# Mixer of a streaming encoder step: five elementwise products moved to GpSimd, two decay levels copied by ScalarE, four levels on 96 columns, and a new order around top-k

## The chip, the cores and the metric

The program runs on the 8 cores of one Trainium2 chip at once. Every core has a tensor engine (TensorE, PE in the profile), a vector engine (VectorE, DVE), an engine for functions (ScalarE, ACT), a general engine (GpSimd, POOL) and a sync engine (SyncE, SP), which here only issues DMAs. The time is device microseconds of the slowest core, taken as the median of several runs.

## The reference, cut to what matters

One inference step of a small trunk. Two request groups (a prompt of 16 + 512 rows and a sample of 64 rows) go through a first SwiGLU FFN, a mixer, and then, on the 90 rows that are still needed, three more FFNs with a pooling mixer between them. Weights are fp32. The change is in the mixer, which runs two token mixers on one input projection:

```python
z = u @ w_in                                   # aq, af, ai, ag, bq, bk, bv, bqi, bki, bw
# A: gated recurrence, 4 heads of 128
log_f = logaddexp(log(lb), log1p(-lb) + log_sigmoid(af))
ka    = (1 - lb) * sigmoid(-af)
diff  = b[t] - b[s]                            # b = cumsum(log_f) in a chunk
att   = einsum('tk,sk,tsk->ts', silu(aq), ka, exp(diff))
o     = (qc * exp(b)) @ state + att @ va
state = exp(b_last) * state + (ka * exp(b_last - b)).T @ va
oa    = rms(o) * o_gain * sigmoid(ag)
# B: attention over the keys that an indexer chooses
score = sum_h relu(bqi_h @ ki.T) * bw_h        # not allowed: NEG_BIG
s     = where(key in top_k(score, 128), q @ k.T, NEG_BIG)
ob    = softmax(s) @ v
y     = concat(oa, ob) @ w_out
```

## The kernel before, in words

**Products.** An fp32 product is made of three products of shorter numbers. Weights are read in units of 128 x 2048 or 128 x 1664 fp32 values (1 MB and less), by DMAs that SP issues into a few buffers. ScalarE rounds a unit to its high part (`high_part`, L459), then VectorE or POOL subtracts this from the unit (`low_part`, L353), and TensorE multiplies high by high, high by the input's low part, and low by high. `low_on_pool` names the units whose low part POOL makes. The two buffers of high and low parts serve the units in turn, so a unit's high part waits until the unit two before it has been used. The units have one fixed order: FFN, then those of the input projection by the names of what they give (`U_AF`, `U_QI`, `U_BQ`, `U_KH`, `U_AQ`, `U_AF2`, `U_AG`, `U_AI`), the output projection (`U_OUT`, four units), the three FFNs (`U_FFN`).

**Order.** There is no scheduler: the order of each engine's instructions is that of the code of its block, and semaphores join the engines. An engine that waits holds all that is behind it.

**The mixer** takes from about 400 to 560 us of the span. In the order of time:
- VectorE subtracts low parts, makes the keys (normalised, turned by their position, added to the cache: L960 to L997, with the five products of L994 on the way; the last of it sets `k_done`), and adds up the scores of the indexer over four heads (L979, L981; `score_done`). L987 adds the mask of what is allowed.
- Top-k is 16 rounds on VectorE (`top_rounds`): MAX8 finds the eight largest of the 90 x 582 scores in each row (L929), MATCH_REPLACE overwrites them (L930). `ROUNDS` says how many rounds stand between the other work: two, then z of heads 2 and 3 (`z_out`, L866) and the low part of `U_AG + 1`; three, then the gates (`gates_sig`, L872, L873); five, then the gates' running sums (`gates_sum`); one, levels 0 and 1; five, then the decayed keys of heads 2 and 3 (`decayed_keys`, L902) and the output gain (L1021).
- The pair weights `att` of the last tile of 128 columns come level by level (`LEVELS`, 64 down to 1, and a diagonal). For level i POOL takes the differences of the running sums (`level_diff`, L1205, L1206), ScalarE their exponential (`level_exp`), VectorE multiplies keys and queries by it (`level`, L923, L924), TensorE multiplies them (`pairs`, L1439, into two banks in turn), and VectorE copies the entries of that level into `att` under a mask (`collect`, L909). So levels go round through four engines, with two buffers.
- After the last round VectorE puts the mask on the logits of a head (`masked`, L1028), ScalarE takes the exponential, VectorE divides by the sum (`probabilities`, L1035, L1036). TensorE turns the probabilities (L1494), ScalarE copies them out of the banks, TensorE multiplies them with the values (L1500). TensorE also turns the decayed keys (L1461), adds up the state up to slot 400 (L1480) and of the last tile (L1486). At L1509 to L1511 it begins with the output of mixer A; the output projection follows.

**Loads.** SP's queue issues the loads of the next stage in the program's order. Those of the first units of `U_FFN[0]` go to buffers that the mixer's data held before, and so wait for `level_done` (all levels collected), `og_done` (output gain), `kd_done` and others. The load of `U_OUT + 3` waits until the low part of `U_OUT` has been made.

## Time and profile before

| what | value |
|---|---|
| time of the runs | 904.42 us median (904.03 to 905.57, 3 runs) |
| profiled execution | 906.73 us, span 904.6 us (the slowest core; the eight go from 895.6 to 904.6) |
| TensorE busy | 866.3 us (96%) |
| VectorE busy | 550.7 us (61%) |
| ScalarE busy | 452.1 us (50%) |
| POOL busy | 46.1 us (5%) |
| moved by DMA | 165.40 MB |

The shares are means over the whole span, in which FFN stages (0 to 400 us and 560 to 905 us) and the mixer lie side by side. What a change in the mixer does is read from the mixer's part alone: from windows of the span, from the chain of work that ended last, and from the instructions in order of time. A time is that of one execution on one core, core 3.

### The profile page before, as it was taken

The page shows a single profiled execution, that of the slowest core. Times are in us where ns is not written, and L with a number is a line of the kernel's source. Part 1 is how long each engine was busy: PE and PEld are TensorE (multiplying, and loading weights), DVE is VectorE, ACT ScalarE, POOL GpSimd, SP SyncE. Part 2 cuts the span into 40 slices and gives each one's busy share as a digit, 9 for nine tenths or more (in the row PEclk, how much of TensorE's full clock was granted, in tenths as well). Part 3 has the DMA queues.
Part 4 walks back from the last instruction along what each step waited for, and adds up shares of the span by engine and source line. Part 5 has one row for each costly group of instructions (what it writes and reads, how often), then busy time and mean ns, then how long its engine had stood idle before and what let it go on. Part 6 is the DMA issues. An engine that isn't in the chain of part 4 may idle for free.

```text
span 904.6 us, 12709 instructions; the slowest of 8 cores (895.6 to 904.6 us)
## 1 busy us (share of the span) xinstructions
PE 866.3 (96%) x5370; PEld 737.0 (81%) x5370; DVE 550.7 (61%) x611; ACT 452.1 (50%) x491; POOL 46.1 (5%) x34
## 2 busy tenths in 40 slices
PE   7999999999999999999999788999999999899995
PEld 7999999999999999998778575666666666666663
DVE  4654444444433343245799986787768788578784
ACT  6434222222223122237959456766667666476662
POOL 0000000000000010010023212000020000200000
PEclk9999999999999999999999799888888888788898
DMA  8332222222222322338335429999999999969800
GB/s 256 124 99 90 94 93 93 94 93 94 65 65 96 96 68 95 103 117 251 126 123 169 145 75 321 342 345 342 334 343 343 345 338 333 345 230 322 290 1 13
DMA packets 26283, 165.40 MB, mean 183 GB/s; under 512 B 3693, under 2 KB 4589, under 8 KB 8948
## 3 DMA queue, kind: packets, MB, share of 16 engines
q1 hardware_dynamic: 25652, 163.55, 53.7%
q10 hardware_dynamic: 576, 1.05, 0.5%
q8 instruction: 42, 0.69, 0.3%
q14 instruction: 13, 0.11, 0.0%
HBM read 163.20 MB, written 1.39 MB: 182 GB/s over the span
## 4 chain that ended last, share of the span: by engine, by line
PE 86%; DVE 8%; ACT 3%; DMA 1%; issue 1%; SPq 0%; DVEq 0%; ACTq 0%
PE ps L1244 43%; PE ps L1263 26%; PE ps L1524 12%; DVE w_low L353 1%; DMA resid<-in_x 1%; DVE mixer L930 1%; DVE smalls L929 1%; PE ps L1552 1%; PE ps L1600 1%; DVE mixer L994 1%; ACT w_high L459 1%; PE ps L1461 1%; PE ps L1307 0%; PE ps L1500 0%; PE ps L1439 0%
## 5 line engine op out<-in xcount | busy, mean ns | idle before, releaser
L353 DVE TENSOR_TENSOR w_low<-raw,w_high 128x2048 fp32r<-128x2048 f32 (+3 forms) x72 | 152.0, 2116 | 78.7 <-ACT w_high L459 43.5
L459 ACT ACTIVATE w_high<-raw_more 128x2048 fp32r<-128x2048 f32 x78 | 149.7, 1920 | 78.3 <-PE ps L1263 30.5
L459 ACT ACTIVATE w_high<-raw 128x2048 fp32r<-128x2048 f32 (+3 forms) x76 | 133.4, 1758 | 107.3 <-PE ps L1244 59.6
L353 DVE TENSOR_TENSOR w_low<-raw_more,w_high 128x2048 fp32r<-128x2048 f32 x76 | 173.7, 2287 | 19.2 <-ACT w_high L459 18.1
L1244 PE MATMUL ps<-x_high,w_high 128*128 128x264 f32 x736 | 149.7, 285 | 0.2 <-ACT mixer L573 0.2
L1244 PE MATMUL ps<-x_low,w_high 128*128 128x264 f32 x736 | 149.4, 284 | 0.0
L1263 PE MATMUL ps<-w_high,tok_high 128*90 128x512 f32 x264 | 116.0, 440 | 0.7 <-DVE tok_low L1120 0.7
L1263 PE MATMUL ps<-w_high,tok_low 128*90 128x512 f32 x264 | 114.5, 434 | 0.0
L1244 PEld LDWEIGHTS ps<-x_low,w_high 128*128 128x128 f32 x736 | 114.4, 189 | 0.0
L1244 PEld LDWEIGHTS ps<-x_high,w_high 128*128 128x128 f32 x736 | 113.2, 188 | 0.4 <-ACT mixer L573 0.3
L1244 PE MATMUL ps<-x_high,w_low 128*128 128x264 f32 x768 | 97.7, 285 | 0.0
L1244 PEld LDWEIGHTS ps<-x_high,w_low 128*128 128x128 f32 x768 | 95.1, 188 | 0.1
L1263 PE MATMUL ps<-w_low,tok_high 128*90 128x512 f32 x264 | 80.8, 434 | 1.7 <-DVE w_low L353 1.7
L1244 PE MATMUL ps<-hid_low,w_high 128*128 128x264 f32 x352 | 71.6, 285 | 0.0
L1244 PE MATMUL ps<-hid_high,w_high 128*128 128x264 f32 x352 | 71.5, 284 | 0.0
L513 ACT ACTIVATE scratch<-scratch 128x528 f32<-128x528 f32 x22 | 14.2, 647 | 109.4 <-DVE scratch L817 109.4
L1263 PEld LDWEIGHTS ps<-w_low,tok_high 128*90 128x90 f32 x264 | 47.1, 180 | 24.9 <-DVE w_low L353 3.3
L1263 PEld LDWEIGHTS ps<-w_high,tok_high 128*90 128x90 f32 x264 | 47.2, 179 | 20.8 <-issue 1.3
L1263 PEld LDWEIGHTS ps<-w_high,tok_low 128*90 128x90 f32 x264 | 47.3, 179 | 19.7 <-issue 0.8
L817 DVE TENSOR_TENSOR scratch<-ps,scratch 128x528 f32<-128x528 f32 x22 | 15.6, 707 | 76.8 <-PE ps L1244 76.5
L1524 PE MATMUL ps<-w_high,hid_t_high 128*90 128x512 f32 x132 | 56.2, 426 | 0.0
L1524 PE MATMUL ps<-w_high,hid_t_low 128*90 128x512 f32 x132 | 55.9, 423 | 0.0
(263 smaller groups left out, 1100.9 us busy)
## 6 DMA issues: line engine op xcount, KB each, us to landing
raw_more<-in_w_up SPq DMA_DIRECT2D x52, 1024.0 KB, 18.1
raw<-in_w_up SPq DMA_DIRECT2D x35, 1024.0 KB, 5.2
raw_more<-in_w_dn SPq DMA_DIRECT2D x26, 1024.0 KB, 17.7
raw<-in_w_dn SPq DMA_DIRECT2D x16, 704.0 KB, 4.3
raw<-in_w_dn SPq DMA_DIRECT2D x7, 1024.0 KB, 17.6
raw<-in_w_out SPq DMA_DIRECT2D x4, 1024.0 KB, 5.4
tail<-in_pool_in SPq DMA_DIRECT2D x1, 2816.5 KB, 26.0
resid<-in_x SPq DMA_DIRECT2D x4, 528.0 KB, 11.4
```

The source lines that it names most:

```text
L353: ops.tensor_tensor(w_low[:, n % 2, 0:w], raw(n), w_high[:, n % 2, 0:w], ALU.subtract) \
L459: a.activation(w_high[:, n % 2, 0:unit_width(n)], raw(n), ACT.Copy).then_inc(high_done, 1)
L513: a.activation(work[:, 0], work[:, 0], ACT.Silu).then_inc(s["silu_done"], 1)
L817: v.tensor_tensor(split(work[:, 0]), pair(4 * (f % 2)), split(rnorm), ALU.mult).then_inc(s["gn_done"], 1)
L929: link(v.max(max8[0:WIN], sc))
L930: link(v.match_replace(sc, max8[0:WIN], sc, TAKEN))
L994: last = v.scalar_tensor_tensor(k[:, t], k[:, t], k_rn[:, t:t + 1], in_a["k_gain"], ALU.mult, ALU.mult)
L1244: ins = mm(ps[:, bank + half, 0:HALF], w[:, m, k], x[:, k_of + k, half * HALF:(half + 1) * HALF], start=(first and k == 0 and i == 0), sto ...
L1263: ins = mm(ps[0:n, bank, 0:w.shape[2]], x[:, k_of + k], w[:, k], start=(first and k == 0 and i == 0), stop=(last and k == w.shape[1] - 1))
L1461: last = transpose(ps[0:ROWS[t], KD_BANKS[t % 2], h * DH:(h + 1) * DH], kd[:, h, t * TILE:t * TILE + ROWS[t]], ident[:])
L1524: ins = mm(ps[0:WIN, bank + b, :], x[:, 2 * i + k], w[:, k, b], start=(first and k == 0 and j == 0), stop=(last and k == 1))
L1552: last = transpose(ps[:, 4 + j % 2, i * WIN:(i + 1) * WIN], hid_tok[0:WIN, j % 2, i * P:(i + 1) * P], ident[0:WIN, 0:WIN])
```

## The change

Work is given to other engines and put in another order; what is computed stays.

- **Low parts.** POOL makes those of `U_AG + 1`, `U_AI`, `U_AI + 1` and `U_OUT` in the mixer; before, it made those of `U_AG`, `U_AI`, `U_AI + 1`. Its first one now waits for `k_done` and not for `score_done`. VectorE makes the one of `U_AQ + 1` ahead of the key work, and the one of `U_AG` ahead of top-k.
- **Products to POOL.** Both `decayed_keys` and the output gain are now POOL's.
- **ScalarE.** The exponentials of `decayed_keys(0)` stand behind the high part of `U_AG`, and the high part of `U_AQ + 1` ahead of the key copies. The high part of `U_OUT` stands behind `decayed_keys(1)`. Levels 64 and 32 (0 and 1) are copied into `att` by ScalarE, block by block, in place of a masked copy by VectorE; a new semaphore `level_copied` joins them.
- **Scores.** The first head's score adds the mask of what is allowed; the addition after the four is gone.
- **Rounds.** z of heads 2 and 3 comes before all rounds; then four rounds, the gates, five, the running sums, one, levels 0 and 1, six.
- **Levels of 8 and less** (differences, exponentials, products, and the collecting from level 16 on) work on columns 32 to 127 (`FINE`).
- **Order of the end.** VectorE: all four masks, then all four probabilities, then levels 2 to 7. TensorE: levels 2 and 3, the probabilities turned and multiplied by the values (into bank 3 and not 6), then levels 4 to 7 and the last tile's state.

```diff
-ROUNDS = 2, 3, 5
+ROUNDS = 4, 5
...
-    return n in (U_AG, U_AI, U_AI + 1) or n in U_FFN
+    return n in (U_AG + 1, U_AI, U_AI + 1, U_OUT) or n in U_FFN
...
-            for name, count in (("level_done", len(LEVELS) + 1), ("og_done", 1)):
+            for name, count in (("level_done", len(LEVELS) - 1), ("og_done", 1)):
...
-            decayed_keys(0)
+            high_part(U_AQ + 1)
             act.wait_ge(unit_used, U_KH + 2)
...
-            high_part(U_AQ + 1)
...
             high_part(U_AG)
+            decayed_keys(0)
             high_part(U_AG + 1)
...
+            def level_copied(i):
+                act.wait_ge(s["level_mm"], i + 1)
+                out = by(ps[:, PAIR_BANKS[i], :], HEADS)
+                h = LEVELS[i]
+                for at in range(0, P, 2 * h):
+                    last = a.activation(att[at:at + h, :, at + h:at + 2 * h], out[at:at + h, :, at + h:at + 2 * h], ACT.Copy)
+                last.then_inc(s["level_copied"], 1)
...
             decayed_keys(1)
+            high_part(U_OUT)
...
-            for i in (2, 3):
-                level_exp(i)
+            level_copied(0)
+            level_exp(2)
+            level_copied(1)
+            level_exp(3)
...
             low_part(dve, v, U_AQ)
-            decayed_keys(0)
+            low_part(dve, v, U_AQ + 1)
...
-            link(v.tensor_tensor(sc, sc, adm, ALU.add))
...
+            low_part(dve, v, U_AG)
+            z_out(1)
             top_rounds(ROUNDS[0])
-            z_out(1)
-            low_part(dve, v, U_AG + 1)
+            gates_sig(1)
             top_rounds(ROUNDS[1])
-            gates_sig(1)
-            top_rounds(ROUNDS[2])
             gates_sum(1)
...
-            top_rounds(5)
-            assert sum(ROUNDS) + 6 == TOP_ROUNDS
-            decayed_keys(1)
-            dve.wait_ge(s["ag_evac"], 1)
-            v.tensor_tensor(ag_tok[0:WIN], ag_tok[0:WIN], in_b["o_gain"][0:WIN], ALU.mult).then_inc(s["og_done"], 1)
+            top_rounds(6)
...
-            pool.wait_ge(s["score_done"], IDX_HEADS)
-            low_part(pool, g, U_AG)
+            def decayed_keys(p):
+                pool.wait_ge(s["kde_done"], p + 1)
+                pool.wait_ge(s["ka_done"], 2 * p + 2)
+                hs = slice(2 * p, 2 * p + 2)
+                g.tensor_tensor(kd[:, hs], kd[:, hs], ka[:, hs], ALU.mult).then_inc(s["kd_done"], 1)
+            pool.wait_ge(s["k_done"], 1)
+            low_part(pool, g, U_AG + 1)
```

On POOL, from its first low part of the mixer to the differences of level 32; L353, L354 are low parts, L1205, L1206 and L1208, L1209 the differences, L1191 the decayed keys, L1218 the output gain. Before:

```order
L353 TENSOR_TENSOR w_low<-raw,w_high 128x2048 [waits unit_used,high_done,score_done]
L353 TENSOR_TENSOR w_low<-raw,w_high 128x1664 [waits unit_used,high_done]
L353 TENSOR_TENSOR w_low<-raw,w_high 128x1664 [waits unit_used,high_done,gate_ls]
L1205 TENSOR_TENSOR scratch<-mixer 128x4x64 [waits scan_done]
L1206 TENSOR_TENSOR scratch<-mixer 128x4x64
```

After, up to the output gain:

```order
L354 TENSOR_TENSOR w_low<-raw,w_high 128x2048 [waits unit_used,high_done,k_done]
L354 TENSOR_TENSOR w_low<-raw,w_high 128x1664 [waits unit_used,high_done]
L354 TENSOR_TENSOR w_low<-raw,w_high 128x1664 [waits unit_used,high_done,gate_ls]
L1191 TENSOR_TENSOR gate<-gate,mixer 128x1056 [waits ka_done,kde_done]
L1208 TENSOR_TENSOR scratch<-mixer 128x4x64 [waits scan_done]
L1209 TENSOR_TENSOR scratch<-mixer 128x4x64
L1208 TENSOR_TENSOR scratch<-mixer 128x8x32 [waits scan_done]
L1209 TENSOR_TENSOR scratch<-mixer 128x8x32
L1191 TENSOR_TENSOR gate<-gate,mixer 128x1056 [waits ka_done,kde_done]
L354 TENSOR_TENSOR w_low<-raw,w_high 128x2048 [waits unit_used,high_done]
L1208 TENSOR_TENSOR scratch<-mixer 128x16x16 [waits decayed_done,scan_done]
L1218 TENSOR_TENSOR mixer<-mixer 90x512 [waits ag_evac]
```

The two products of decayed keys and the low part of `U_OUT` now stand ahead of the differences of level 16, and the output gain behind those of level 8.

On VectorE, behind the second mask (L1028 and L1030 mask a head, L923, L924 and L932, L933 are a level's products, L909 and L918 collect a level, L1035 and L1036 make probabilities). Before:

```order
L923 TENSOR_TENSOR mixer<-scratch,mixer 128x16x16 [waits decay_done]
L924 TENSOR_TENSOR mixer<-scratch,mixer 128x16x16
L909 COPY_PREDICATED mixer<-mixer,ps 128x512 [waits level_mm]
L1028 ISA late,smalls<-ps,mixer 90x582 [waits logit_mm]
...
L923 TENSOR_TENSOR mixer<-scratch,mixer 128x32x8 [waits level_mm,decay_done]
L924 TENSOR_TENSOR mixer<-scratch,mixer 128x32x8
L909 COPY_PREDICATED mixer<-mixer,ps 128x512 [waits level_done,level_mm]
L1035 RECIPROCAL smalls<-smalls 90x1 [waits exp_done]
L1036 TENSOR_SCALAR late<-late,smalls 90x582 [waits dve_step]
```

After:

```order
L932 TENSOR_TENSOR mixer<-scratch,mixer 128x16x16 [waits decay_done]
L933 TENSOR_TENSOR mixer<-scratch,mixer 128x16x16
L1028 ISA late,smalls<-ps,mixer 90x582 [waits logit_mm]
...
L932 TENSOR_TENSOR mixer<-scratch,mixer 128x4x6x8 [waits level_mm,decay_done]
L933 TENSOR_TENSOR mixer<-scratch,mixer 128x4x6x8
L1035 RECIPROCAL smalls<-smalls 90x1 [waits exp_done]
L1036 TENSOR_SCALAR late<-late,smalls 90x582 [waits dve_step]
...
L918 COPY_PREDICATED mixer<-mixer,ps 128x4x96 [waits level_mm,level_copied]
L932 TENSOR_TENSOR mixer<-scratch,mixer 128x4x12x4 [waits level_mm,decay_done]
```

The collecting of levels 0 and 1 is gone from between the masks, and no level stands between the probabilities any more.

On TensorE, from the last level to the output (L1439 and L1453 are levels, L1494 and L1502 turn the probabilities, L1500 and L1507 multiply them by the values, L1486 and L1514 are the last tile's state, L1509 and L1523 the first product of the output). Before:

```order
L1439 MATMUL ps<-mixer 128x128 [waits level_done]
L1486 MATMUL ps<-mixer,late 128x128 x4
L1494 MATMUL ps<-ident,late 100x90 [waits p_done]
...
L1500 MATMUL ps<-late,mixer 128x360 [waits p_evac,level_done]
L1500 MATMUL ps<-late,mixer 128x360 [waits p_evac] x5
L1509 MATMUL ps<-late,gate 90x128 [waits state_in,s400_done,qs_done]
```

After:

```order
L1502 MATMUL ps<-ident,late 100x90 [waits p_done]
...
L1507 MATMUL ps<-late,mixer 128x360 [waits p_evac] x6
L1453 MATMUL ps<-mixer 128x96 [waits level_done,decayed_done]
...
L1453 MATMUL ps<-mixer 128x96 [waits level_done]
L1514 MATMUL ps<-mixer,late 128x128 x4
L1523 MATMUL ps<-late,gate 90x128 [waits s400_done,state_in,qs_done,level_done]
```

The products of probabilities and values stood behind all levels and waited for `level_done`; now they stand ahead of the last four levels, and the output's first product has that wait.

## Rows read from the trace of the kernel before

**Rows 1.** Windows: stretch, length, busy PE, PEld, DVE, ACT, POOL, clock, DMA share, GB/s.

```profile
470.00:535.00 65.00, 53.44 (x304) 44.12 (x303) 60.29 (x123) 41.90 (x64) 16.35 (x16) 0.92 0.38 123
560.00:670.00 110.00, 108.17 (x427) 73.44 (x426) 83.53 (x67) 75.57 (x71) 4.55 (x1) 0.81 1.00 341
```

**Rows 2.** Chain of waits, end of the mixer: start us, us, engine, line.

```profile
532.05 2.02 PE ps L1439 x16
534.08 0.89 PE ps L1486 x8
534.97 2.09 PE ps L1494 x24
537.06 3.86 PE ps L1500 x12
```

**Rows 3.** By source line: count, ns least, median, most, from when to when.

```profile
L994 DVE SCALAR_TENSOR_TENSOR mixer<-mixer,smalls x5: 343/348/4715, 463.8 to 469.3; 128x128 f32<-128x128 f32 x5
L929 DVE MAX8 smalls<-mixer x16: 754/766/768, 471.5 to 511.8; 90x8 f32<-90x582 f32 x16
L930 DVE MATCH_REPLACE8 mixer<-smalls,mixer x16: 745/747/750, 472.4 to 512.7; 90x582 f32<-90x582 f32 x16
L353 POOL TENSOR_TENSOR w_low<-raw,w_high x4: 3788/4183/4672, 464.5 to 774.8; 128x2048 fp32r<-128x2048 f32 x2, 128x1664 fp32r<-128x1664 f32 x2
```

**Rows 4.** Order of time, POOL: start us, us, work, [idle before, releaser].

```profile
464.52 4.67 POOL L353 TENSOR_TENSOR w_low<-raw,w_high 128x2048 fp32r<-128x2048 f32 x1 [59.03 <-ACT w_high L459]
```

**Rows 5.** Order of time, VectorE, from 447 to 525 us.

```profile
447.40 1.26 DVE L902 TENSOR_TENSOR gate<-gate,mixer 128x1056 f32<-128x1056 f32 x1 [2.33 <-ACT gate L581]
...
456.55 0.52 DVE L979 TENSOR_SCALAR mixer<-mixer,smalls 90x582 f32<-90x582 f32 x1 [0.63 <-ACT mixer L573]
457.10 0.82 DVE L981 SCALAR_TENSOR_TENSOR mixer<-mixer,smalls 90x582 f32<-90x582 f32 x1
...
460.24 0.77 DVE L987 TENSOR_TENSOR mixer<-mixer 90x582 f32<-90x582 f32 x1
...
471.54 0.76 DVE L929 MAX8 smalls<-mixer 90x8 f32<-90x582 f32 x1
...
474.85 1.32 DVE L866 TENSOR_TENSOR mixer<-ps,scratch 128x528 f32<-128x528 f32 x2
476.09 2.28 DVE L353 TENSOR_TENSOR w_low<-raw,w_high 128x2048 fp32r<-128x2048 f32 x1
...
483.92 1.26 DVE L872 SCALAR_TENSOR_TENSOR gate<-mixer,gate 128x1056 f32<-128x1056 f32 x1 [0.69 <-ACT gate L550]
...
503.64 0.85 DVE L923 TENSOR_TENSOR mixer<-scratch,mixer 128x256 f32<-128x256 f32 x1
...
514.65 0.68 DVE L1021 TENSOR_TENSOR mixer<-mixer 90x512 f32<-90x512 f32 x1
...
516.54 0.76 DVE L1028 CUSTOM_DVE_ANT_0 late<-ps,mixer 90x582 f32<-90x582 f32 x1
...
518.40 0.41 DVE L923 TENSOR_TENSOR mixer<-scratch,mixer 128x256 f32<-128x256 f32 x1
...
519.07 0.72 DVE L909 COPY_PREDICATED mixer<-mixer,ps 128x512 f32<-128x512 uint32 x1
...
524.63 0.14 DVE L1035 RECIPROCAL smalls<-smalls 90x1 f32<-90x1 f32 x1
```

**Rows 6.** Order of time, TensorE: units U_AQ + 1 and U_AF2.

```profile
450.76 0.47 PE L1263 MATMUL ps<-w_high,x_high 128*90 128x512 f32 x1 [1.36 <-ACT w_high L459]
...
466.37 4.06 PE L1244 MATMUL ps<-x_high,w_low 128*128 128x264 f32 x32
```

**Rows 7.** VectorE by line and form, 440 to 545 us: busy, mean ns, idle.

```profile
L1036 DVE TENSOR_SCALAR late<-late,smalls 90x582 f32<-90x582 f32 x4 | 2.9, 724 | 0.1
```

**Rows 8.** Windows, a narrow one.

```profile
512.40:519.20 6.80, 4.41 (x20) 3.66 (x21) 6.59 (x16) 2.39 (x4) 0.00 (x0) 0.50 0.00 1
```

**Rows 9.** Waits of ScalarE, 560 to 780 us: in total, times, longest.

```profile
ACT w_high L459 <- PE ps L1263: 26.8, 22, 1.6
```

More of the change, by code:

```diff
@@ L961, in _ @@
             last.then_inc(s["ki_done"], 1)
-            low_part(dve, v, U_AQ + 1)
             for t in range(TILES):
@@ L1045, in _ @@
             level(3)
-            collect(1)
-            probabilities(0)
-            probabilities(1)
+            for h in range(HEADS):
+                probabilities(h)
+            collect(2)
             level(4)
-            collect(2)
-            probabilities(2)
-            probabilities(3)
+            collect(3)
             level(5)
-            collect(3)
+            collect(4)
             level(6)
-            collect(4)
             for i in (5, 6, 7):
                 collect(i)
-            low_part(dve, v, U_OUT)
             low_part(dve, v, U_OUT + 1)
@@ L1196, in _ @@
             low_part(pool, g, U_AI + 1)
+            decayed_keys(0)
             def level_diff(i):
-                h = LEVELS[i]
+                h, start = LEVELS[i], FINE if i > 2 else 0
                 pool.wait_ge(s["scan_done"], 2)
@@ L1202, in level_diff @@
                     pool.wait_ge(s["decayed_done"], i - 1)
-                bv, ev = (x.rearrange("p a (n x) -> p a n x", x=2 * h) for x in (zf[:, :, LAST0:SLOTS], decay[i % 2]))
-                ref = bv[:, :, :, h - 1:h].to_broadcast([P, HEADS, P // (2 * h), h])
+                bv, ev = (x[:, :, start:].rearrange("p a (n x) -> p a n x", x=2 * h)
+                          for x in (zf[:, :, LAST0:SLOTS], decay[i % 2]))
+                ref = bv[:, :, :, h - 1:h].to_broadcast([P, HEADS, (P - start) // (2 * h), h])
                 g.tensor_tensor(ev[:, :, :, 0:h], ref, bv[:, :, :, 0:h], ALU.subtract)
                 g.tensor_tensor(ev[:, :, :, h:], bv[:, :, :, h:], ref, ALU.subtract).then_inc(s["diff_done"], 1)
-            for i in range(len(LEVELS)):
+            level_diff(0)
+            level_diff(1)
+            decayed_keys(1)
+            low_part(pool, g, U_OUT)
+            level_diff(2)
+            level_diff(3)
+            pool.wait_ge(s["ag_evac"], 1)
+            g.tensor_tensor(ag_tok[0:WIN], ag_tok[0:WIN], in_b["o_gain"][0:WIN], ALU.mult).then_inc(s["og_done"], 1)
+            for i in range(4, len(LEVELS)):
                 level_diff(i)
@@ L1473, in _ @@
             logits(2)
-            pairs(2)
             logits(3)
@@ L1481, in _ @@
             last.then_inc(s["s400_mm"], 1)
-            for i in range(3, 8):
-                pairs(i)
-            for h in range(HEADS):
-                c = slice(h * DH, (h + 1) * DH)
-                last = mm(ps[:, STILE_BANK, c], kd_tok[:, 4, c], va[:, 4, c], start=True, stop=True)
-            last.then_inc(s["stile_mm"], 1)
+            pairs(2)
+            pairs(3)
             pe.wait_ge(s["p_done"], HEADS)
@@ L1502, in _ @@
             last.then_inc(s["pv_mm"], 1)
+            for i in range(4, len(LEVELS) + 1):
+                pairs(i)
+            for h in range(HEADS):
+                c = slice(h * DH, (h + 1) * DH)
+                last = mm(ps[:, STILE_BANK, c], kd_tok[:, 4, c], va[:, 4, c], start=True, stop=True)
+            last.then_inc(s["stile_mm"], 1)
+            pe.wait_ge(s["level_done"], len(LEVELS) - 1)
             pe.wait_ge(s["qs_done"], 1)
```

61 lines of the change are left out of this document (29 added, 32 removed).

## The prediction, made before the changed kernel had run

> **What bounds the kernel now.** I read four views in this order. The windows by stage come first [rows 1]. From 560 to 670 us TensorE is busy for 108.17 of 110.00 us, so there its own work is the time; from 470 to 535 us, the second half of the mixer, it is busy for only 53.44 of 65.00 while VectorE is busy for 60.29. The reader is to see that the bound changes hands there. The chain of waits comes next [rows 2]: the mixer's last link on VectorE is the collecting of levels; from 532.05 TensorE works alone, one step behind the other: last levels, tile state, turned probabilities (2.09), probabilities times values (3.86), until 540.92, where the products of the mixer's output begin. Third, what one instruction costs, by source line [rows 3]: of VectorE's five key products of L994 the median took 348 ns and one took 4715 ns. Fourth, the instructions in order of time on POOL, VectorE and TensorE [rows 4 to 6], for what stands in front of each wait.
>
> So the mixer is bound by VectorE from about 456 to 532 us and by a chain on TensorE for nine microseconds more. What comes after it is TensorE's own work, and I take it as unchanged: it moves with the mixer's end.
>
> **The change, in three stretches.** Durations are those of the profiled execution: span 904.6, its own time 906.73, the median of the runs 904.42. Starts are compared from row to row, which counts overlaps and hand-overs.
>
> *A, up to the first round of top-k (471.54 before).* The 4715 ns product stands beside POOL's subtraction of unit U_AG, 4.67 us from 464.52 [rows 3, 4]: VectorE stood still until POOL had finished. Afterwards that subtraction is VectorE's, and POOL waits for k_done, behind the last key product. Gain 4.715 - 0.348 = 4.37. Next, the first decayed keys (1.26) leave VectorE, and the subtraction of U_AQ+1 moves into the idle 2.33 ahead of them [rows 5], because ScalarE no longer does ten exponentials before that unit's high part. On TensorE that late high part is the idle 1.36 ahead of unit U_AQ+1 [rows 6]. What ends last here are the scores, which wait for TensorE and not for VectorE, so I count 1.36 and not what VectorE saves. Then the adding of the admission mask goes (0.77), and the first score takes the three-operand form, 0.82 for 0.52 [rows 5]: gain 0.47. A = 4.37 + 1.36 + 0.47 = 6.2. Bounds: 4.4 if only the stall goes, 7.1 if a whole subtraction of 2.28 off VectorE's path counts in place of 1.36. The ten exponentials go between two high parts that waited for TensorE; without that idle time they would make unit U_AG+1 late by their whole length.
>
> *B, top-k to the first mask (516.54 before).* With A, VectorE is through with the keys at 465.3. Now it subtracts U_AG (2.28) and then takes z of heads 2 and 3 before any round. That z waits for unit U_AF2 on TensorE, whose last products ended at 466.37 + 4.06 = 470.43 [rows 6] and now end 1.36 sooner, at 469.1: the subtraction lies wholly in this wait. With 1.24 for z (474.85 to 476.09 [rows 5]) the rounds begin at 470.3. From 471.54 to 516.54 were 45.00 us. Out of these go: z, 1.24; the subtraction of U_AG+1, 2.20 (2.28 less 0.08 of overlap with its neighbour, as z's 1.32 shows); the wait for the gate, 0.69; the second decayed keys and the output gain, 1.26 + 0.68 less two such overlaps, 1.78; and twice 0.44 in level 1, whose products took 0.85 beside POOL's differences instead of 0.41 [rows 5], and those differences now come later. Together 6.8. Added are two stalls behind POOL: its products of U_AG+1 (4.67) and U_AI (3.79) run from 469.1 to 477.6, while four rounds of about 1.6 end near 476.8, so the gates wait 0.8; and the output gain, 512 of 2048 columns of 4.67, an estimate of 1.2, of which I take 0.3. The first mask then starts at 470.3 + 45.0 - 6.8 + 1.1 = 509.6, so A and B give 6.9 and B alone 0.7. Bounds of B: -3.1, if the gates meet U_AI's whole 3.79 and the output gain its 1.2; +1.8 without either stall. The sixteen rounds are unchanged in number and length; they are what hides POOL's products.
>
> *C, first mask to the first output product.* Before: 516.54 to 540.92, 24.4 us. After, VectorE does four masks in a row (two took 1.86, so 3.72), level 2 (518.40 to 519.07, 0.67), level 3 on 96 of 128 columns (0.50, three quarters of it), and four probabilities of 0.724 [rows 7] with 0.11 for each reciprocal (0.14 less an overlap [rows 5]), 3.34. The mean of 0.724 already holds two of four stalled by POOL. Sum 8.2. Behind it TensorE turns the probabilities and multiplies them, 2.09 + 3.86, then levels 4 to 7, four times 1.01 (two took 2.02), and the tile state, 0.89 [rows 2]. Total 8.2 + 5.95 + 4.93 = 19.1, gain 5.3. Levels 64 and 32 are copied by ScalarE beside VectorE's rounds; collecting levels 16 and 8 and preparing 4 and 2 lies beside the 5.95 on TensorE. The two subtractions of U_OUT (4.4 on VectorE before) lay beside those products already, so taking one away counts nothing. Bounds: narrower products would give up to 1 us more; if VectorE and TensorE alternate over all of levels 4 to 7 as with the idle steps before, 0.72 a level for the collecting [rows 5], up to 3 less.
>
> ScalarE now waits in level 2's exponential for POOL's difference, which stands behind the second decayed keys (an estimate of 3.79 x 1056 / 1664 = 2.41) and U_OUT's 4.67. Queued behind that exponential are ScalarE's copies of the turned keys, for which TensorE waits before logits 2 and 3, and these hold masks 2 and 3. Level 1 comes 6.1 earlier than 503.64, at 497.5; behind it POOL has 2.41, 4.67 and two differences of 256 columns, an estimate of 0.6 each by the same scale, so the exponential can start near 506. Masks 2 and 3 come at 509.6 + 1.86 + 0.67 = 512.1: six microseconds are left for the exponential, the copies and the logits, which I take as enough. Logits 2 also wait until mask 0 has left its bank, with mask 1 and level 2 (0.93 + 0.67) as cover, logits 3 until mask 1 has. Each microsecond that they are late comes off C.
>
> Sum: 6.2 + 0.7 + 5.3 = 12.2. The profiled execution would take 906.73 - 12.2 = 894.5, and by the median 904.42 - 12.2 = 892.2 us.
>
> **A rule weighed.** The L994 row beside POOL's [rows 3, 4] shows VectorE stopped until POOL's whole instruction had ended; MAX8 and the replacing never took over 768 and 750 ns, though two POOL subtractions ran beside them. So I count B's two stalls, 1.1, at POOL's whole remaining length. If 4715 ns were that one place's own, without effect elsewhere, B would have no stall: sum 13.3, time 891.1. The Trainium skill ("SBUF — State Buffer", "Who interferes with whom") states an exclusive lock between GpSimd and VectorE instructions with two SBUF inputs, held for the whole instruction by whichever issues first. By this the trace agrees, the sum is 12.2, and the rule speaks against a part of the change: a POOL product that starts just ahead of a two-input product costs its whole rest.
>
> **Rivals.**
> 1. *That order goes wrong at one place.* The second decayed keys wait on POOL for ScalarE's exponentials, which end about when VectorE does level 1. If POOL is first, level 1 stands still for 2.41, and the time is 892.2 + 2.4 = 894.6. For it: level 1's 0.85 in place of 0.41. Against: ScalarE's other exponentials stand ahead of them in its queue, so level 1 should be first. 0.10.
> 2. *TensorE runs C at half its clock.* From 512.4 to 519.2 us the granted clock was 0.50, that is 1.2 GHz, after TensorE had waited for the decayed keys [rows 8]. Such a stretch of 6.8 us laid over the 10.9 us of C on TensorE costs 3.4: 895.6. For it: in the new order TensorE waits in front of the probabilities too. Against: the mean of 0.92 from 470 to 535 us [rows 1] leaves 65 x 0.08 / 0.5 = 10.4 us at half clock in 65, so most stretches are not. 0.17.
> 3. *The transfers of the next stage bound it.* Their share is 1.00 from 560 to 670 us [rows 1]. The loads of that stage stand in SP's queue behind the last collected level. The last pairs ended at 534.08 before [rows 2]; now they end the tile state (0.89) ahead of the output products, at 540.92 - 12.2 - 0.89 = 527.8, 6.3 earlier; and one load less stands behind a subtraction of U_OUT on VectorE, 2.28 [rows 5]. If only these 8.5 us counted, the time would be 895.9. Against: ScalarE's high parts, first readers of the loads, waited for TensorE and no row has them waiting for a transfer [rows 9]. 0.05.
> 4. *Slower.* POOL's products also hold top-k. The five that are new beside it (U_AG+1 4.67, twice 2.41, U_OUT 4.67, output gain 1.2) would stop the rounds for 15.4 us: 892.2 + 15.4 = 907.6. It decides from 12.2 us of stopped rounds on. For it: POOL's work beside top-k more than doubles. Against: the narrow spread of MAX8 and the replacing. 0.03.
> 5. *No change*, if the wait for probabilities and levels on TensorE grows by what VectorE saves: 904.4. Against: both are added up in C. 0.03.
> 6. *More*, 889.5, if A and C reach their upper bounds. 0.04.
>
> **How the numbers follow.** The forecast, 890 to 894.3, has 0.58. Two tenths of a per cent, 1.8 us, is about what a measurement of this kernel tells from nothing. Faster: 0.58 + 0.10 + 0.17 + 0.05 + 0.04 = 0.94; same 0.03, slower 0.03. The range goes up over rivals 1 to 3 and over 2 us for ScalarE's late copies, to 898, and down to 888.5, the upper bounds of A, B and C with a microsecond over.
>
> **What would show it.** A: all five L994 near 348 ns, and k_done some 6 us earlier. B: first mask near 509.6; MAX8 still at 766 ns beside POOL. C: probabilities times values ahead of the pairs of level 4, and 19 us from first mask to output product. I am wrong if a key product or level 1 shows a duration over 2 us, if the first mask gains under 4 us, or if masks 2 and 3 wait for logits.

## The result: 893.2 us, and the profile after

The changed kernel took 893.16 us (median; 892.25 to 894.69) beside 904.97 for the kernel before on the same chip: a ratio of 0.9872, 95% interval 0.9854 to 0.9890, or 11.6 us less. 892.2 was forecast. (The 874.95 us that stands below for one kernel, all moves together, is the median of three runs at 868.76 to 869.70 and three at 880.20 to 881.55, in which one pair of cores had a lower mean granted clock, 0.953.) The page of the profiled execution (892.25 us) begins with the span and the busy shares:

```profile
span 890.4 us, 12705 instructions; the slowest of 8 cores (883.4 to 890.4 us)
PE 860.2 (97%) x5370; PEld 735.2 (83%) x5370; DVE 536.9 (60%) x604; ACT 449.6 (50%) x492; POOL 54.7 (6%) x38
```

The slowest core is now core 4, and cores differ by a microsecond or two all through the mixer. So I read every core's first mask and first output product and take the mean of the eight:

| mean over 8 cores, us | before | after | difference |
|---|---|---|---|
| keys done | 472.44 | 466.03 | 6.4 |
| first round of top-k | 472.35 | 471.46 | 0.9 |
| first mask | 517.37 | 510.34 | 7.0 |
| first output product | 543.28 | 531.69 | 11.6 |
| SP issues the four loads behind `level_done` | 539.74 | 531.66 | 8.1 |

The mixer ends 11.6 us sooner, and so does the program. The stages of [rows 1], with two narrower windows (the same columns):

```profile
470.00:535.00 65.00, 60.96 (x358) 50.61 (x357) 52.26 (x114) 43.60 (x74) 29.64 (x21) 0.91 0.41 139
511.10:520.00 8.90, 8.88 (x44) 6.59 (x45) 6.92 (x21) 6.29 (x13) 1.81 (x4) 0.68 0.08 34
520.00:534.10 14.10, 13.59 (x103) 11.27 (x101) 7.01 (x20) 5.81 (x11) 1.34 (x3) 1.00 0.00 1
560.00:670.00 110.00, 108.37 (x436) 73.66 (x436) 84.52 (x67) 77.72 (x72) 4.55 (x1) 0.83 1.00 340
```

Before, VectorE was the busier engine from 470 to 535 us [rows 1]; now TensorE is, with 60.96 of 65. From 511.1 to 534.1 it hardly stops. VectorE in order of time shows what stands in front of its waits (as in [rows 5]):

```profile
472.02 1.33 DVE L879 TENSOR_TENSOR mixer<-ps,scratch 128x528 f32<-128x528 f32 x2 [3.33 <-PE ps L1255]
480.28 1.42 DVE L885 SCALAR_TENSOR_TENSOR gate<-mixer,gate 128x1056 f32<-128x1056 f32 x1 [0.41 <-ACT gate L551]
512.14 0.76 DVE L1028 CUSTOM_DVE_ANT_0 late<-ps,mixer 90x582 f32<-90x582 f32 x1
516.02 0.76 DVE L1028 CUSTOM_DVE_ANT_0 late<-ps,mixer 90x582 f32<-90x582 f32 x1 [1.27 <-PE ps L1463]
517.49 0.76 DVE L1028 CUSTOM_DVE_ANT_0 late<-ps,mixer 90x582 f32<-90x582 f32 x1 [0.46 <-PE ps L1463]
519.15 0.86 DVE L1036 TENSOR_SCALAR late<-late,smalls 90x582 f32<-90x582 f32 x1
520.80 0.52 DVE L1036 TENSOR_SCALAR late<-late,smalls 90x582 f32<-90x582 f32 x1
530.15 0.61 DVE L918 COPY_PREDICATED mixer<-mixer,ps 128x384 f32<-128x384 uint32 x1 [4.49 <-issue]
```

z waits for TensorE's unit U_AF2 (3.33 on this core, some 1.8 on the seven others), masks 2 and 3 wait for logits, and the collecting of level 4 waits 4.49 us while TensorE is at the probabilities. The chain of waits over the same end (as in [rows 2]):

```profile
508.82 0.63 ACT scratch L655
511.12 2.89 PE ps L1475 x12
514.01 1.71 PE ps L1462 x2
517.45 3.64 PE ps L1493 x32
523.92 1.22 PE ps L1502 x12
531.31 2.02 PE ps L1453 x16
533.34 0.92 PE ps L1514 x8
534.26 0.29 PE ps L1523 x2
```

TensorE turns keys, makes logits, adds up the state, turns and multiplies probabilities and ends with levels and tile state: one step behind the other. POOL in order of time shows what ScalarE's exponential at 508.82 had waited for: the differences of level 16 (507.58), behind U_OUT's low part (503.08) and the second decayed keys (501.07), which had themselves waited 3.69 us for ScalarE's ten exponentials (L582):

```profile
472.16 8.42 POOL L354 TENSOR_TENSOR w_low<-raw,w_high 128x2048 fp32r<-128x2048 f32 x2 [65.52 <-PE ps L1255]
486.67 2.06 POOL L1191 TENSOR_TENSOR gate<-gate,mixer 128x1056 f32<-128x1056 f32 x1
501.07 2.05 POOL L1191 TENSOR_TENSOR gate<-gate,mixer 128x1056 f32<-128x1056 f32 x1 [3.69 <-ACT gate L582]
503.08 4.53 POOL L354 TENSOR_TENSOR w_low<-raw,w_high 128x2048 fp32r<-128x2048 f32 x1
507.58 0.61 POOL L1208 TENSOR_TENSOR scratch<-mixer 128x256 f32<-128x256 f32 x1
509.73 1.26 POOL L1218 TENSOR_TENSOR mixer<-mixer 90x512 f32<-90x512 f32 x1
519.19 0.51 POOL L1208 TENSOR_TENSOR scratch<-mixer 128x192 f32<-128x192 f32 x1 [3.30 <-DVE mixer L933]
```

### The profile page after: what moved, and what is told of

Same layout as the page of the kernel before. It is cut to its first block, busy times and chain, and to the rows that moved or that the text cites. A ratio compares the mean times of both kernels' runs of the same rounds, so it can differ in the third digit from the quotient of the medians.

```text
span 890.4 us, 12705 instructions; the slowest of 8 cores (883.4 to 890.4 us)
## 1 busy us (share of the span) xinstructions
PE 860.2 (97%) x5370; PEld 735.2 (83%) x5370; DVE 536.9 (60%) x604; ACT 449.6 (50%) x492; POOL 54.7 (6%) x38
## 4 chain that ended last, share of the span: by engine, by line
PE 90%; issue 2%; ACT 2%; DVE 2%; POOL 2%; DMA 1%; DVEq 0%; SPq 0%; POOLq 0%; ACTq 0%
PE ps L1255 45%; PE ps L1274 27%; PE ps L1538 12%; PE ps L1318 1%; DVE w_low L354 1%; DMA resid<-in_x 1%; POOL w_low L354 1%; ACT w_high L460 1%; PE ps L1566 1%; PE ps L1614 1%; POOL gate L1191 0%; PE ps L1600 0%; PE ps L1493 0%; PE ps L1462 0%; PE ps L1475 0%
## 5 line engine op out<-in xcount | busy, mean ns | idle before, releaser
L354 DVE TENSOR_TENSOR w_low<-raw,w_high 128x2048 fp32r<-128x2048 f32 (+3 forms) x71 | 149.9, 2114 | 80.4 <-ACT w_high L460 43.8
L354 DVE TENSOR_TENSOR w_low<-raw_more,w_high 128x2048 fp32r<-128x2048 f32 x76 | 173.6, 2286 | 15.7 <-ACT w_high L460 14.8
L1274 PE MATMUL ps<-w_high,tok_high 128*90 128x512 f32 x264 | 114.1, 432 | 0.7 <-DVE tok_low L1115 0.7
L1274 PE MATMUL ps<-w_high,tok_low 128*90 128x512 f32 x264 | 112.4, 426 | 0.0
```

The source lines that it names most:

```text
L354: ops.tensor_tensor(w_low[:, n % 2, 0:w], raw(n), w_high[:, n % 2, 0:w], ALU.subtract) \
L1274: ins = mm(ps[0:n, bank, 0:w.shape[2]], x[:, k_of + k], w[:, k], start=(first and k == 0 and i == 0), stop=(last and k == w.shape[1] - 1))
```

## The experiments

They ran on other chips, which the record numbers: 14 (POOL waits for the keys, keys and gain on VectorE, VectorE collects, all columns), 0 (old order, the two with U_OUT on VectorE, levels first) and 1 (the rest). The kernel before took 885.42, 885.03 and 884.70 us there (885.41 beside the last row), so I take the first chip, whose number is not on record, to be another. The changed kernel was run again on chip 1 alone, so differences of medians go across chips; each ratio is against the kernel before on the row's own chip, and two rows that differ by 0.003 have intervals that touch. The two columns on the right are means over the eight cores of one execution; of the kernel before, the first chip's trace stands for the mixer.

| kernel | us | ratio to before, 95% interval | loads issued, mean | output product, mean |
|---|---|---|---|---|
| the changed kernel again | 874.35 | 0.9874 (0.9855 to 0.9894) | 532.10 | 532.12 |
| before, POOL waits for the keys | 881.07 | 0.9962 (0.9936 to 0.9987) | 535.92 | 539.37 |
| keys and gain on VectorE | 877.13 | 0.9910 (0.9890 to 0.9930) | 534.02 | 534.05 |
| VectorE collects 64 and 32 | 874.13 | 0.9875 (0.9858 to 0.9892) | 531.17 | 531.19 |
| all columns | 875.35 | 0.9879 (0.9850 to 0.9908) | 532.47 | 532.50 |
| old order ahead of the scores | 876.68 | 0.9904 (0.9880 to 0.9928) | 534.17 | 534.20 |
| U_OUT on VectorE | 874.94 | 0.9884 (0.9858 to 0.9910) | 532.37 | 532.40 |
| the same, state ahead of logits | 875.83 | 0.9895 (0.9873 to 0.9918) | 533.79 | 533.81 |
| levels first | 869.33 | 0.9823 (0.9802 to 0.9845) | 526.45 | 532.52 |
| levels first, loads held back | 874.79 | 0.9889 (0.9870 to 0.9908) | 531.90 | 531.73 |
| levels early | 874.31 | 0.9879 (0.9864 to 0.9894) | 525.75 | 536.85 |
| all moves together | 874.95 | 0.9862 (0.9798 to 0.9926) | 525.92 | 532.22 |

**The kernel before with one edit: POOL waits for the keys.**

```diff
-            pool.wait_ge(s["score_done"], IDX_HEADS)
+            pool.wait_ge(s["k_done"], 1)
             low_part(pool, g, U_AG)
```

> The kernel before with one edit: POOL's first subtraction (unit U_AG) waits for k_done and not for score_done, so it no longer starts ahead of VectorE's key products. Theory V (the prediction's term of 4.4 us): the five key products all take about 348 ns, VectorE reaches top-k and the first mask 4.4 us sooner, and the time falls from 905 to about 900.6 us. Rival (TensorE holds this stretch): VectorE gets there sooner and then waits for unit U_AF2 or for the gates, the first mask gains under 1.5 us, and the time stays over 903.5 us.

The view by source line has the five key products alike, beside [rows 3]:

```profile
L994 DVE SCALAR_TENSOR_TENSOR mixer<-mixer,smalls x5: 346/348/355, 465.7 to 466.8; 128x128 f32<-128x128 f32 x5
```

In the mean over the cores the first round comes 3.7 us sooner, the first mask 3.0, the output product 3.9 and the end 3.4 (885.42 x 0.0038). The stall was on the path; a part returns as a longer wait for the gates, 1.18 for 0.69.

**Three products back on VectorE.**

```diff
             gates_sig(1)
+            decayed_keys(0)
...
-            top_rounds(6)
+            top_rounds(1)
+            decayed_keys(1)
+            top_rounds(5)
+            dve.wait_ge(s["ag_evac"], 1)
+            v.tensor_tensor(ag_tok[0:WIN], ag_tok[0:WIN], in_b["o_gain"][0:WIN], ALU.mult).then_inc(s["og_done"], 1)
```

> The changed kernel with three products given back to VectorE: the decayed keys of heads 0 and 1 behind the gates, those of heads 2 and 3 behind the first of the last six rounds, the output gain behind the last round. Theory V (VectorE's path from top-k sets the end): the first mask comes 1.26 + 1.26 + 0.6 = 3.1 us later and the time rises from 893.2 to about 896.2 us. Theory T (in the changed kernel TensorE is busy without a gap from the third tile of turned keys to the output, and what starts it is ScalarE behind POOL's differences of level 16): the first mask comes 3.1 us later, but the turned keys come no later, logits 2 wait for the mask by under 1 us, and the time rises by 0 to 1.2 us, to 893.2 to 894.4.

The first mask came 2.7 us later (513.30 for 510.57), loads and output product 1.9 later, and the median is 2.8 higher. That is nearer to V's 3.1 than to T's 1.2 at most: logits 2 stand behind the first mask, so TensorE's closing run moves with it, less what mask 2 waits less (0.40 for 1.01). Giving these products to POOL is worth two to three of the 3.1 us that they cost on VectorE.

**Levels 64 and 32 collected by VectorE.**

```diff
             level(2)
+            level_copied(0)
             masked(2)
             masked(3)
             level(3)
+            level_copied(1)
```

(`level_copied` is here a masked copy on VectorE; ScalarE's two calls are out.)

> The changed kernel with levels 64 and 32 collected by VectorE under their masks, behind the products of levels 16 and 8, as before, and no copies by ScalarE. Theory V (each collect lies on VectorE's path): two collects of 0.72 us, time up by about 1.4 us to 894.6. Theory T (VectorE waits at mask 2 for logits anyway, 0.9 us in the mean over the cores, and TensorE has its own work until the probabilities come): the first collect disappears in that wait, the second moves the probabilities by 0.5 to 0.7 us, and the time rises by 0 to 0.5 us.

874.13 for 874.35: no cost. Mask 2's wait fell from 1.01 to 0.12 us in the mean, which is where the first copy went. ScalarE's copies gain nothing in this order.

**All columns.**

```diff
-FINE = 32
+FINE = 0
```

> The changed kernel with FINE at 0: levels 16 to 1 on all 128 columns again. Theory V (narrower products and collects count on the closing chain): up by 0.7 to 1 us, to 894. Theory T (16 products of 96 columns took 2.02 us in the changed kernel and 16 of 128 columns took 2.02 us before; TensorE's products do not get shorter and VectorE's hide behind them): no difference, 893.2 within 0.5 us.

One microsecond more in the medians, 0.4 by the ratios and 0.4 at the output product, inside both intervals: what the narrow columns give is not settled.

**The old order ahead of the scores.**

```diff
-            high_part(U_AQ + 1)
+            decayed_keys(0)
             act.wait_ge(unit_used, U_KH + 2)
...
+            high_part(U_AQ + 1)
...
             high_part(U_AG)
-            decayed_keys(0)
```

(and VectorE's subtraction of U_AQ + 1 behind the key work again)

> The changed kernel with the old order ahead of the scores: ScalarE makes the ten exponentials of the decayed keys of heads 0 and 1 before the high part of unit U_AQ + 1, and VectorE subtracts that unit behind the key work. Theory of the prediction: TensorE waits 1.36 us ahead of that unit, all units behind it come 1.36 us later, z of heads 2 and 3 (which waits for unit U_AF2) and the rounds with it, and the time rises by 1.4 to 894.6. Rival (the wait is taken up by VectorE's keys, scores and top-k): z waits less, the rounds begin as early, and the time stays at 893.2 within 0.5 us.

The median is 2.3 us higher, more than either theory said, and loads and output product come 2.1 later. The rounds began 1.1 later, as the theory says, and the gates another 1.4, which it did not see. ScalarE and VectorE in order of time:

```profile
477.53 1.28 ACT L547 ACT_TABLE_LOAD   x1
```

```profile
482.52 1.26 DVE L885 SCALAR_TENSOR_TENSOR gate<-mixer,gate 128x1056 f32<-128x1056 f32 x1 [1.85 <-ACT gate L551]
```

In the changed kernel the ten exponentials stood late enough that ScalarE's table for them was still loaded when the gates' exponential came; in the old order it is loaded again in front of the gates, whose wait is 1.85 and not 0.41. The Trainium skill ("ScalarE activation tables: per-element evaluation and per-set limits", "What a function is on this engine") puts functions of different sets one load of 1283 ns apart; the trace agrees, with 1.28 us.

**U_OUT back on VectorE, then the state ahead of the logits.**

```diff
-    return n in (U_AG + 1, U_AI, U_AI + 1, U_OUT) or n in U_FFN
+    return n in (U_AG + 1, U_AI, U_AI + 1) or n in U_FFN
...
             level(5)
+            low_part(dve, v, U_OUT)
             collect(4)
```

> The changed kernel with the subtraction of unit U_OUT given back to VectorE, behind the products of level 2, where VectorE waited 4.5 us for TensorE. Theory T: POOL's differences of level 16 come about 4.5 us sooner, ScalarE's exponential and its copies of turned keys with them, TensorE turns the rest of the keys about 3.5 us sooner; logits 2 still wait for the first mask, so part of it is kept: the first output product comes 1 to 2.5 us sooner and the time falls to 891 to 892. Theory V (the first mask and VectorE's path set the end, POOL's work is hidden): no gain, 893.2 within 0.5 us.

No gain: T falls again. The last keys were turned about 4 us sooner against the first mask, and TensorE then waited for that mask (core 0):

```profile
506.71 0.65 PE L1475 MATMUL ps<-ident,gate 128*128 128x128 f32 x4 [0.20 <-ACT late L692]
510.85 1.91 PE L1462 MATMUL ps<-mixer 128*90 128x512 f32 x2 [3.49 <-DVE smalls L1030]
```

In the second kernel the products of the state up to slot 400 stand in that wait:

```diff
+            pe.wait_ge(s["kd_evac"], TILES)
+            for h in range(HEADS):
+                c = slice(h * DH, (h + 1) * DH)
...
             logits(2)
             logits(3)
```

> As the one before it, and TensorE adds up the state up to slot 400 (3.8 us in the changed kernel) ahead of logits 2 and 3, where it would wait for the first mask. Theory T: this work fills the wait, TensorE has 3 to 4 us less behind the mask, the first output product comes 3 to 4 us sooner than in the changed kernel and the time falls to 889.5 to 890.5. Rival: logits 2 and 3 come later behind it, masks 2 and 3 and the probabilities wait, and the time does not fall below 892.5.

The waits of mask 3 vanished and the probabilities came 0.8 us sooner, but the output product 1.7 later than in the changed kernel. Windows (columns as above) and TensorE in order of time, on core 1:

```profile
515.00:520.00 5.00, 2.95 (x20) 2.79 (x21) 4.53 (x13) 4.19 (x7) 1.89 (x4) 0.70 0.02 3
520.00:525.00 5.00, 5.00 (x20) 3.68 (x19) 2.83 (x3) 2.68 (x7) 0.27 (x1) 0.50 0.03 3
```

```profile
518.18 3.84 PE L1502 MATMUL ps<-ident,late 90*100 90x90 f32 x24 [1.77 <-DVE late L1036]
521.82 6.73 PE L1507 MATMUL ps<-late,mixer 100*128 100x360 f32 x12
```

TensorE, out of work early, waited 1.77 us for the probabilities; the granted clock was then 0.50, that is 1.2 GHz, and turning and multiplying took 3.84 and 6.73 us, for 2.25 and 4.02 with levels first. In the mean over the cores the granted clock was at 0.50 for 7.7 us between first mask and output product, in the changed kernel for 4.0. What was saved came back as half clock.

**Levels first.** TensorE's order of before, in the changed kernel:

```diff
             pairs(3)
+            for i in range(4, len(LEVELS) + 1):
+                pairs(i)
...
             pe.wait_ge(s["p_done"], HEADS)
...
-            for i in range(4, len(LEVELS) + 1):
-                pairs(i)
```

(the last tile's state moves along, and ScalarE's exponentials of levels 2 and 1 go ahead of its copies)

> The changed kernel with TensorE's closing order as before: levels 4 to 1, the diagonal and the last tile's state ahead of turning the probabilities and multiplying them (and ScalarE's exponentials of levels 2 and 1 ahead of its copies). Theory V and T agree that the products of probabilities and values hide the collecting and preparing of these levels: without them TensorE waits for VectorE between the levels. In the changed kernel VectorE waited 1.3 and 4.5 us there beside those products, in the kernel before TensorE waited 0.95, 1.8 and 0.15 us between levels; so the first output product comes 2 to 3.5 us later and the time rises to about 896. Rival (order on TensorE does not matter, the work is the same): 893.2 within 0.8 us.

Both theories miss: 5 us faster (5.6 beside U_OUT on VectorE, which ran on the same chip), with the output product 0.4 us later. What moved is SP's issue of the loads behind `level_done`. SP in order of time, first of the kernel before with POOL's wait moved, then of the changed kernel on chip 1, then of levels first (one core each):

```profile
536.33 0.33 SPq L380 DMA_DIRECT2D raw<-in_w_out  x1
536.79 3.33 SPq L380 DMA_DIRECT2D raw_more<-in_w_up  x4
```

```profile
507.50 0.34 SPq L381 DMA_DIRECT2D raw<-in_w_out  x1
532.98 3.15 SPq L381 DMA_DIRECT2D raw_more<-in_w_up  x4
```

```profile
528.67 3.08 SPq L381 DMA_DIRECT2D raw_more<-in_w_up  x4
```

And the waits of ScalarE's high parts from 540 to 870 us (in total, times, longest), in the changed kernel on chip 1, slowest core, and on the first chip:

```profile
ACT w_high L460 <- DMA raw_more<-in_w_dn: 9.4, 8, 1.9
ACT w_high L460 <- DMA raw_more<-in_w_up: 5.0, 3, 2.9
ACT w_high L460 <- DMA raw<-in_w_up: 2.9, 3, 1.8
ACT w_high L460 <- DMA raw<-in_w_dn: 0.9, 1, 0.9
```

```profile
ACT w_high L460 <- PE ps L1274: 33.4, 29, 1.2
ACT w_high L460 <- PE ps L1538: 27.0, 24, 1.4
```

On the first chip no core has a wait for a transfer, before or after; there the FFN runs at a granted clock of 0.83. On chip 1 the same window has 0.98 and TensorE is idle for 5.4 of 110 us:

```profile
560.00:670.00 110.00, 104.63 (x462) 70.06 (x461) 91.04 (x72) 81.72 (x76) 4.53 (x1) 0.98 1.00 338
```

So theory L: on these chips the transfers set the time of the FFN stages, and the end moves with the issue of the loads. Its tests: hold the loads back and change nothing else, or bring them earlier still.

```diff
-            for name, count in (("level_done", len(LEVELS) - 1), ("og_done", 1)):
+            for name, count in (("level_done", len(LEVELS) - 1), ("og_done", 1), ("pv_mm", 1)):
```

> The kernel with TensorE's closing order as before (levels first, 869.3 us), and SP waits for pv_mm too before it issues the four loads: they come at about 532.5 in place of 526.4 us, and nothing else moves. Theory L: the time rises by 4.5 to 6 us, to 874 to 875.5. Theory M (something else in that order of TensorE made it faster): the time stays at 869.3 within 1 us.

874.79: the loads 5.45 us later, the time 5.46 us longer (5.8 by the ratios, each on its own chip), the output product no later. Theory M falls. The changed kernel itself is the base of this comparison:

> The changed kernel itself once more, on the same chip as the experiments around it. Theory L (on a chip whose TensorE runs the FFN stages at a granted clock of 0.98, the transfers set their time, so the end moves with the issue of the four loads behind level_done): those loads were issued at 531.7 us in the changed kernel's first trace, as in the kernel with VectorE's collects (531.2), so the time is near that one's, 874 to 875. Theory M (the mixer's end on TensorE sets it everywhere): output products at 531.7 and 531.2, so also 874 to 875. Both are told apart by the next two.

**Levels early.**

```diff
             level(3)
-            for h in range(HEADS):
-                probabilities(h)
             collect(2)
...
             for i in (5, 6, 7):
                 collect(i)
+            for h in range(HEADS):
+                probabilities(h)
```

(on top of the order with levels first; and TensorE's state up to slot 400 head by head between the pairs, ScalarE's copy of it behind the last exponential)

> The kernel with levels first, taken further: VectorE does levels 2 to 7 ahead of the probabilities, TensorE adds up the state up to slot 400 head by head between the pairs, and ScalarE copies that state behind the last exponential of the levels. Theory L: the last level is collected 2 to 4 us sooner, the four loads are issued at 523 to 524.5 us and the time falls by 1.5 to 3.5 us below 869.3. Theory M: the output products come no sooner than 532.5 us, since TensorE has the same work and no idle time to save, and the time is 869.3 or more.

The loads came only 0.7 us sooner, and the probabilities so late that TensorE waited 2.3 us for them on every core. On six cores its granted clock then fell to 0.50, on two (3 and 5) it did not. Core 6 and core 3:

```profile
531.38 3.17 PE L1511 MATMUL ps<-ident,late 90*100 90x90 f32 x24 [2.31 <-DVE late L1035]
528.29 2.30 PE L1511 MATMUL ps<-ident,late 90*100 90x90 f32 x24 [2.32 <-DVE late L1035]
```

Multiplying them by the values took 6.33 us behind the first and 4.02 behind the second. The output product came 4.3 us later than with levels first, and the time rose by 5.0: here theory L's forecast fails and M's holds. So there are two ends, and the later counts. From load issue to the end nine kernels, levels first among them, take 342.0 to 343.1 us; levels early takes 348.6, but 337.5 from its output product, where levels first takes 336.8. Eight of the nine issue loads and begin the output product within 0.2 us of each other, so by these 337 us their output product alone would have let them end some 5 us sooner. The kernel before with POOL's wait moved takes 345.2 from its loads. There a load of 1024 KB for U_OUT + 3 is issued right ahead of the four (536.33), since the subtraction that frees its buffer comes late; at 341 GB/s it is 3.1 us of transfer, which would be the difference. That one was not tried by itself.

**All moves together** (on top of the order with levels first).

```diff
+            level_diff(2)
+            level_diff(3)
             low_part(pool, g, U_OUT)
-            level_diff(2)
-            level_diff(3)
...
+            for h in range(3):
+                state_400_of(h)
             logits(2)
             logits(3)
             pairs(2)
             pairs(3)
+            state_400_of(3).then_inc(s["s400_mm"], 1)
...
             collect(2)
+            probabilities(0)
+            probabilities(1)
             level(4)
             collect(3)
+            probabilities(2)
+            probabilities(3)
```

> Levels first as in the kernel at 869.3 us, and three moves so that neither TensorE nor the loads wait: POOL makes the differences of levels 16 and 8 ahead of the subtraction of U_OUT (ScalarE's turned keys come about 4 us sooner), TensorE adds up the state of three heads ahead of logits 2 and 3 and of the fourth behind the pairs of level 8, and VectorE does the probabilities two by two between the levels. Theory L + T (the time is the later of two ends: load issue + 342.4, output product + 337.0 us, both from the kernels run so far): loads at 522.5 to 524, output products at 529 to 530, so 866 to 867. Rival (TensorE idles for a microsecond or two in front of a level or of the probabilities and its granted clock then falls to 0.50, as in the kernel with the state ahead of the logits): the output products come at 532 or later and the time is 869 or more.

The rival holds. No mask waits any more, but on core 3 TensorE idles in front of the levels, 0.55 and 1.46 us, its granted clock is 0.50 from 521.4 to 524.8, and the three levels there take 4.55 us where levels first has 3.04:

```profile
518.61 1.13 PE L1454 MATMUL ps<-mixer 128*128 128x96 f32 x8 [0.55 <-DVE mixer L932]
521.21 4.55 PE L1454 MATMUL ps<-mixer 128*128 128x96 f32 x24 [1.46 <-DVE mixer L932]
```

Seven of eight cores show that stretch. The output products come at 532.2, as with levels first, and the loads at 525.9, not at 522.5 to 524: by the two ends that gives 868.3 and 869.2, where the shorter three runs lie. They are not told apart from levels first (868.99 to 870.18), which no kernel tried here beats.

## Why the prediction was right, and where it was not

**Stretch A held in its sum, with terms off.** The stall is gone, as predicted: the key products take 346 to 356 ns, and the experiment prices it at 3.4 to 3.9 us against 4.37. Undoing the move of U_AQ + 1 makes the keys and the first round 1.1 later, against 1.36; the other 1.4, a table load in front of the gates, lies in stretch B and was not counted. Keys done: 6.4 sooner, against 6.2. So about 1.5 of it is left where 0.47 was counted for the mask; it was not tried by itself.

**Stretch B held.** The first mask came 7.0 us sooner in the mean, against 6.9. The rounds began 0.9 sooner (1.2 predicted), because z waits for U_AF2 however early the keys are, and from there to the mask took 38.9 us (39.3 predicted). The stall at the gates was 0.16, where 0.8 was counted: POOL's first two products ran into the rounds and MAX8 stayed at 754 to 768 ns beside them. That takes rival 4 away.

**Stretch C came near its gain with a wrong step.** 19.1 us were predicted from first mask to output product, the mean is 21.35; the kernel before, 24.4 on the core that I read, has 25.9 in the mean, so the gain was 4.6 against 5.3. The step that failed is "six microseconds are left for the exponential, the copies and the logits, which I take as enough". ScalarE's exponential began at 507.0 in the mean over the cores (508.82 on core 4), 3.3 us ahead of the first mask, where the sum has 3.6. From there mask 2 took 6.8 us to come, not 6.1: ScalarE had two other copies and level 3's exponential in between (509.36 to 510.44 on core 4), and TensorE the third tile of keys only 2.3 us behind the start of the exponential. So masks 2 and 3 waited 0.9 and 0.2 us in the mean, which I had named as a sign of being wrong (0.8 and 0.95 before). TensorE had waited 3.5 us for that tile on core 4; behind it it had no pause, and ran at 0.68 until 520: the half clock of rival 2 lies in C, as it did before [rows 8]. In the mean over the cores it lasts 3.5 us between first mask and output product, before 6.7 (2.7 on the core that I read). Half of these 3.2 us, 1.6, is an estimate of what the clock can have given to C at most; no term held it, so that part of the agreement is luck. And C is not VectorE's work followed by TensorE's: the two collects that I took out cost nothing to put back.

One figure of the list of rivals does not add up: the upper bounds of A and C give 14.1 us and 890.3, not 889.5.

**"It moves with the mixer's end" held on the first chip only.** There the rest, time minus output product, is 361.7 us before and 361.5 after. On the other chips rival 3, to which I gave 0.05, is the mechanism: the loads' issue decided in nine of twelve kernels. It was hidden because the chips give nearly the same gain, the loads coming 8.1 us sooner with one load of about 3.1 us less ahead of them. The row of waits in [rows 9] was evidence for granted clocks of 0.81 to 0.88 in that stage, those of the eight cores in that execution, and for no others. Whether levels first is faster on the first chip too was not tried; its output products come no sooner.

**Rival 1 did not occur:** level 1's products took 0.42 each, and POOL's second product began at 501.07, behind them, by 0.15 us there and on the other cores. No term of the sum held so small a margin.

## What to carry to other kernels

A slow instruction beside POOL's row is a place to look for time: one wait moved was worth 3.4 us. Where a stage's loads stand behind another stage's last semaphore, the order that frees their buffers first can be worth more than the order that ends first, so find both ends (first product and first load) and look which is later. And when work is taken off an engine with a clock that falls, look at what it does next: an engine that waits can give the saving back at half speed.

## What the runs showed of the hardware

- **The granted clock goes with what bounds the FFN stage.** From 560 to 670 us the changed kernel has a granted clock of 0.83 on the first chip and 0.98 on chip 1 (slowest cores). From 540 to 870 us ScalarE never waits for a transfer on the one and waits 18.2 us for them on the other. The chip itself is not needed for it: in the profiled execution of all moves together two cores had 0.81 and no such wait, the other six had 1.00 and from 5.6 to 13.9 us of such waits. The DMA share was 0.99 or 1.00 on all eight, so it does not tell the two apart. Core 0 and core 3:

```profile
560.00:670.00 110.00, 108.65 (x431) 74.03 (x430) 84.44 (x66) 76.28 (x70) 4.56 (x1) 0.81 1.00 338
560.00:670.00 110.00, 106.89 (x480) 71.65 (x479) 93.94 (x74) 85.11 (x78) 4.58 (x1) 1.00 1.00 337
```

- **VectorE and POOL also block each other with one input.** The probabilities' scaling reads one tile from SBUF; it took 0.86 us at 519.15 beside POOL's differences (519.19) and 0.52 at 520.80 without, with the same times on all eight cores; POOL's second difference there took 0.72 in place of 0.50. With levels early no POOL work stands beside the four, and all take 0.52. The Trainium skill ("SBUF — State Buffer", "Who interferes with whom") says that instructions of this kind (`tensor_scalar`) can enter a mode with two ports and then contend with GpSimd, while others with one SBUF input do not. The trace agrees, and MAX8, with one input, shows no such stretch.
- **Half clock behind short waits.** Waits of TensorE of 1.77 us in one kernel and 1.46 in another stood ahead of stretches at 0.50. In the kernel with levels early the same wait of 2.3 us was followed by 0.50 on six cores and by full clock on two. What tells them apart is open.
